# Half chunks as filler behind both products of a level of a delta-rule inversion, with the second factor transposed from the first

### Which function is being tuned?

```python
kb = k * beta[..., None]
a_strict = jnp.where(strict, jnp.einsum("bhnid,bhnjd->bhnij", kb, k) * decay, 0.0)
eye = jnp.eye(c, dtype=f32)
t_mat = lax.linalg.triangular_solve(eye + a_strict, jnp.broadcast_to(eye, a_strict.shape),
                                    left_side=True, lower=True)
u = jnp.einsum("bhnij,bhnjd->bhnid", t_mat, v * beta[..., None])
w = jnp.einsum("bhnij,bhnjd->bhnid", t_mat, kb * jnp.exp(gc)[..., None])
```

### Which lines change?

The unit of filling becomes half a chunk, one row block of 128 tokens: all counts of the plan are doubled, and `fill` runs one row block at a time. In the levels a half chunk stands behind Y2, behind every dU, and behind a new step `tr`, where before one whole chunk stood behind dT (behind dU64 in group 0, and none there in group 1). The product dT and its subtraction are gone: from the second level on T is the transpose of U as the level before left it, made behind Y on TensorE and copied by VectorE before U's next update. Behind wT, u0 and S stands half a chunk each. In group 1 one chunk less stands behind gcb (8 instead of 9), one behind PT (none before), and half a chunk behind o (two chunks before).

```diff
@@ -70,36 +70,35 @@
 GLA_STEPS = (["small", "cw", "smallT", "blrT", "gc", "gkT", "bqT", "bkT", "lv_eye"]
              + [f"lv{b}" for b in LEVELS] + ["kd", "bS", "bo0", "bo1", "obT0", "obT1"])
 GDN_STEPS = (["zqT", "zkT", "zvT", "gcb", "ssq", "ktok", "vtok", "khT", "A", "PT", "Y1"]
-             + [f"{w}{b}" for b in LEVELS[1:-1] for w in ("Y", "dU", "dT")]
-             + ["Y64", "dU64", "wT", "u0", "S", "v1", "oi", "o", "oaT"])
+             + ["Y2", "dU2"] + [f"{w}{b // d}" for b in LEVELS[2:] for w, d in (("Y", 1), ("tr", 2), ("dU", 1))]
+             + ["wT", "u0", "S", "v1", "oi", "o", "oaT"])
 STEPS = GLA_STEPS + [f"{s}.{g}" for g in range(NG) for s in GDN_STEPS]
 
 FIRST_BLOCKS = 2
 SPAN_BLOCKS = [7, 4 + PRE, 1 + NC]
+LEVEL_FILL = {"Y2": 1, "dU2": 1, **{f"{w}{b // d}": 1 for b in LEVELS[2:] for w, d in (("tr", 2), ("dU", 1))}}
 SPANS = [
-    {"small": 1, "smallT": 0, "cw": 1, "blrT": 2, "gc": 1, "gkT": 4, "bkT": 2, "lv_eye": 2, "lv1": 2, "lv2": 1,
-     "lv4": 2, "lv8": 1, "lv16": 2, "lv32": 1, "lv64": 2, "kd": 1, "bo1": 3},
+    {"small": 2, "smallT": 0, "cw": 2, "blrT": 4, "gc": 2, "gkT": 8, "bkT": 4, "lv_eye": 4, "lv1": 4, "lv2": 2,
+     "lv4": 4, "lv8": 2, "lv16": 4, "lv32": 2, "lv64": 4, "kd": 2, "bo1": 6},
 ] + [
     {f"{k}.0": v for k, v in
-     {"gcb": 9, "ssq": 2, "vtok": 1, "khT": 1, "PT": 1, "dT2": 1, "dT4": 1, "dT8": 1, "dT16": 1, "dT32": 1,
-      "dU64": 1, "wT": 1, "o": 3}.items()},
+     {"gcb": 18, "ssq": 4, "vtok": 2, "khT": 2, "PT": 2, **LEVEL_FILL, "wT": 1, "u0": 1, "S": 1, "o": 5}.items()},
     {f"{k}.1": v for k, v in
-     {"gcb": 9, "ssq": 1, "vtok": 1, "khT": 1, "PT": 0, "dT2": 1, "dT4": 1, "dT8": 1, "dT16": 1, "dT32": 1,
-      "wT": 1, "o": 2}.items()},
+     {"gcb": 16, "ssq": 2, "vtok": 2, "khT": 2, "PT": 2, **LEVEL_FILL, "wT": 1, "u0": 1, "S": 1, "o": 1}.items()},
 ]
 
 
 def fillers():
 
     out = {s: [] for s in STEPS}
-    q = FIRST_BLOCKS * BCH
+    q = FIRST_BLOCKS * BCH * NM
     for span, blocks in zip(SPANS, SPAN_BLOCKS):
-        assert sum(span.values()) == blocks * BCH, span
+        assert sum(span.values()) == blocks * BCH * NM, span
         for s in STEPS:
             n = span.get(s, 0)
             out[s] = out[s] + list(range(q, q + n))
             q += n
-    assert q == len(BLOCKS) * BCH
+    assert q == len(BLOCKS) * BCH * NM
     return out
 
 
@@ -314,7 +313,7 @@
                 return "Y", g * 6 + LEVELS.index(int(base[1:]))
             if base in ("Y1",) or base[:2] == "dU":
                 return "U", g * 7 + (1 if base == "Y1" else LEVELS.index(int(base[2:])) + 1)
-            if base[:2] == "dT":
+            if base[:2] == "tr":
                 return "T", g * 6 + LEVELS.index(int(base[2:])) + 1
             if base[:2] == "lv":
                 return "attn_tmp", (1 if base == "lv_eye" else LEVELS.index(int(base[2:])) + 2)
@@ -351,7 +350,7 @@
 
         def chunks_before(i):
 
-            return FIRST_BLOCKS * BCH + sum(len(FILL[s]) for s in STEPS[:i])
+            return FIRST_BLOCKS * BCH + sum(len(FILL[s]) for s in STEPS[:i]) // NM
 
         class Splitter:
 
@@ -1129,14 +1128,14 @@
                 stt(units(T_["T"]), units(T_["gB"]), -1.0, idb, ALU.mult, ALU.add).then_inc(sem("T"), 1)
                 for i, b in enumerate(LEVELS[1:]):
 
+                    if i:
+                        result(f"tr{b // 2}" + s)
+                        dve.wait_ge(sem("T"), 6 * g + i)
+                        nc.vector.tensor_copy(T_["T"], pair(f"tr{b // 2}" + s)).then_inc(sem("T"), 1)
+                        sp_.rest()
                     result(f"dU{b}" + s)
-                    if b != 64:
-                        result(f"dT{b}" + s)
                     dve.wait_ge(sem("U"), 7 * g + i + 1)
                     tt(T_["U"], T_["U"], pair(f"dU{b}" + s), ALU.subtract).then_inc(sem("U"), 1)
-                    if b != 64:
-                        dve.wait_ge(sem("T"), 6 * g + i + 1)
-                        tt(T_["T"], T_["T"], pair(f"dT{b}" + s), ALU.subtract).then_inc(sem("T"), 1)
                     sp_.rest()
                 result("oi" + s)
                 tt(units(T_["inter"], GH), units(pair("oi" + s)[:, 0:512], GH),
@@ -1334,30 +1333,32 @@
                 if i >= 2:
                     wait(pe, drained(STEPS[i - 2]))
 
-            def chunk(x, m_banks, lhs, k0, start, stop):
-
-
-                pe.wait_ge(sem("w_lo"), x + 1)
+            def chunk(x, m_banks, lhs, k0, start, stop, rows=range(NM)):
+
+
+                if 0 in rows:
+                    pe.wait_ge(sem("w_lo"), x + 1)
                 wh, wl = w_hi[x % NSPLIT], w_lo[x % NSPLIT]
-                for m in range(NM):
+                for m in rows:
                     for k in range(CT):
                         cs, ms = slice(k * CB, (k + 1) * CB), slice(m * P, (m + 1) * P)
                         mm(m_banks[m], lhs[0][:, k0 + k, ms], wh[:, cs], start=(start and k == 0), stop=False)
                         mm(m_banks[m], lhs[0][:, k0 + k, ms], wl[:, cs], start=False, stop=False)
                         i = mm(m_banks[m], lhs[1][:, k0 + k, ms], wh[:, cs], start=False,
                                stop=(stop and k == CT - 1))
-                i.then_inc(sem("chunk"), 1)
-
-            def project(x):
+                if NM - 1 in rows:
+                    i.then_inc(sem("chunk"), 1)
+
+            def project(x, rows=range(NM)):
 
                 b, h = divmod(x, BCH)
-                if h == 0 and b >= 2:
+                if h == 0 and b >= 2 and 0 in rows:
                     pe.wait_ge(sem("z"), b - 1)
-                chunk(x, (bank(2 * (b % 2)), bank(2 * (b % 2) + 1)), (hTh, hTl), h * CT, h == 0, h == BCH - 1)
+                chunk(x, (bank(2 * (b % 2)), bank(2 * (b % 2) + 1)), (hTh, hTl), h * CT, h == 0, h == BCH - 1, rows)
 
             def fill(step):
-                for x in FILL[step]:
-                    project(x)
+                for q in FILL[step]:
+                    project(q // NM, (q % NM,))
 
             pe.wait_ge(sem("ident"), 1)
             for m in range(NM):
@@ -1533,13 +1534,12 @@
                     pe.wait_ge(sem("L"), 7 * g + j + 2)
                     pe.wait_ge(sem("U"), 7 * g + j + 1)
                     lvl(f"Y{b}", lambda o, u, sl: mm(o[:, sl], L[:, sl], T_["U"][:, sl], start=True, stop=True))
+                    if j:
+                        lvl(f"tr{b // 2}", lambda o, u, sl: tr(o[:, sl], T_["U"][:, sl], ident))
                     pe.wait_ge(sem("Y"), 6 * g + j + 1)
                     pe.wait_ge(sem("T"), 6 * g + j + 1)
                     lvl(f"dU{b}", lambda o, u, sl: mm(o[:, sl], T_["T"][:, sl], T_["Y"][:, sl], start=True,
                                                       stop=True))
-                    if b != 64:
-                        lvl(f"dT{b}", lambda o, u, sl: mm(o[:, sl], T_["Y"][:, sl], T_["T"][:, sl], start=True,
-                                                          stop=True))
                 pe.wait_ge(sem("U"), 7 * g + 7)
                 pe.wait_ge(sem("kbg"), g + 1)
                 pe.wait_ge(sem("kdec"), g + 1)
```

### Where does the old version spend its time?

One profiled execution on the slowest core, in us unless ns is written; L12 is line 12 of the kernel. 1 busy time (PEld: TensorE's weight loads), 2 busy tenths in 40 slices (PEclk: granted clock), 3 DMA queues, 4 the chain that ended last, 5 costly groups with the idle time before them and its releaser, 6 DMA issues.

```text
span 2090.4 us, 21286 instructions
## 1 busy us (share of the span) xinstructions
PE 1926.0 (92%) x8774; PEld 1263.9 (60%) x8774; DVE 638.4 (31%) x674; ACT 427.5 (20%) x431; POOL 177.3 (8%) x212
## 2 busy tenths in 40 slices
PE   5999889999988899997999999999999999999996
PEld 4677767887777788886455435553555445543552
DVE  3256747434643455533011111111011101111112
ACT  3343345223432333342000000000000000000001
POOL 4000041410141100000000000000000000000000
PEclk8999989999989999997999999999999999999998
DMA  6344434423431355656788988898889988898885
GB/s 188 121 161 141 145 118 135 133 76 120 138 125 61 87 182 186 217 190 252 291 343 351 422 355 356 352 421 356 354 359 376 401 354 353 358 422 354 354 361 213
DMA packets 117375, 537.22 MB, mean 257 GB/s; under 512 B 5628, under 2 KB 5692, under 8 KB 100044
## 3 DMA queue, kind: packets, MB, share of 16 engines
q1 hardware_dynamic: 116592, 534.80, 65.9%
q0 software_dynamic: 736, 1.74, 0.4%
HBM read 534.42 MB, written 2.10 MB: 257 GB/s over the span
## 4 chain that ended last, share of the span: by engine, by line
PE 82%; DVE 6%; DMA 4%; ACT 3%; issue 3%; POOL 1%; SPq 0%; DVEq 0%; POOLq 0%; ACTq 0%
PE psum L1707 18%; PE psum L1735 11%; PE psum L1690 11%; PE psum L1345 10%; PE psum L1347 9%; PE psum L1346 9%; PE psum L1724 6%; DMA arena<-in_w 4%; DVE w_lo L924 2%; PE psum L1535 1%; ACT w_hi L671 1%; PE psum L1538 1%; PE psum L1541 1%; DMA arena<-in_w_in 1%; PE psum L1378 1%
## 5 line engine op out<-in xcount | busy, mean ns | idle before, releaser
L1707 PE MATMUL psum<-arena 128*64 128x512 f32 x2048 | 443.0, 593 | 12.1 <-DVE arena L1302 12.1
L924 DVE TENSOR_TENSOR w_lo<-arena,w_hi 128x2048 fp32r<-128x2048 f32 x120 | 276.8, 2308 | 347.0 <-ACT w_hi L671 340.7
L1345 PE MATMUL psum<-w_hi,hT_hi 128*128 128x512 f32 x832 | 341.9, 411 | 35.3 <-DVE w_lo L924 21.0
L1707 PEld LDWEIGHTS psum<-arena 128*64 128x64 f32 x2048 | 174.8, 137 | 270.0 <-issue 270.0
L1347 PE MATMUL psum<-w_hi,hT_lo 128*128 128x512 f32 x832 | 336.1, 404 | 0.0
L1346 PE MATMUL psum<-w_lo,hT_hi 128*128 128x512 f32 x832 | 335.9, 404 | 0.0
L671 ACT ACTIVATE w_hi<-arena 128x2048 fp32r<-128x2048 f32 x120 | 229.3, 1913 | 318.7 <-PE psum L1347 312.3
L1735 PE MATMUL psum<-arena 128*64 128x512 f32 x1024 | 237.1, 611 | 26.7 <-issue 12.6
L1690 PEld LDWEIGHTS psum<-arena 128*128 128x128 f32 x1024 | 225.9, 311 | 11.8 <-POOL arena L649 6.2
L1690 PE MATMUL psum<-arena 128*128 128x128 f32 x1024 | 224.6, 381 | 6.1 <-POOL arena L649 6.1
L1345 PEld LDWEIGHTS psum<-w_hi,hT_hi 128*128 128x128 f32 x832 | 161.2, 194 | 77.5 <-DVE w_lo L924 17.2
(11 more groups left out here) (325 smaller groups left out, 1210.2 us busy)
## 6 DMA issues: line engine op xcount, KB each, us to landing
arena<-in_w SPq DMA_DIRECT2D x192, 2048.0 KB, 15.2
arena<-in_w_in SPq DMA_DIRECT2D x88, 1024.0 KB, 5.0
arena<-in_w_out SPq DMA_DIRECT2D x16, 1024.0 KB, 5.2
arena<-in_w_oa SPq DMA_DIRECT2D x8, 1024.0 KB, 5.1
arena<-in_w_ob SPq DMA_DIRECT2D x8, 1024.0 KB, 5.2
arena<-in_x SPq DMA_DIRECT2D x4, 1024.0 KB, 7.7
out_y<-arena SPq DMA_DIRECT2D x2, 1024.0 KB, 4.0
arena<-in_norm_final POOLq DMA_DIRECT2D x1, 1024.0 KB, 5.3
```

What stands on the lines that cost most here:

```text
L924: tt(w_lo[x % NSPLIT], ringA[:, x % RING_A, :], w_hi[x % NSPLIT].bitcast(F32), ALU.subtract)\
L1345: mm(m_banks[m], lhs[0][:, k0 + k, ms], wh[:, cs], start=(start and k == 0), stop=False)
L1707: i = mm(bank(w)[e * CAP:(e + 1) * CAP, :], xeT[:, h * HT + k, e * CAP:(e + 1) * CAP], ringM[:, (j + e) % RING_M, k * CB:(k + 1) * CB], st ...
```

### How fast was the old version?

| | us |
|---|---|
| time before, median of 3 runs | 2086.9 (2085.53 to 2087.71) |
| profiled execution, span from first to last instruction | 2090.4 |
| TensorE products busy in the span | 1926.0 (92%) |
| VectorE busy | 638.4 (31%) |
| ScalarE busy | 427.5 (20%) |
| mean granted TensorE clock | 0.971 |

### What was predicted before the run?

TensorE was taken to set the pace, its total work unchanged, so only idle and slow-clock time could change. Terms +2.1 - 1.4 - 9.0 + 0.7 = -7.6 gave 2079.3 us, range 2064 to 2089.

### Faster or slower?

New time over old: 1.0069, so slower.

| | before | after |
|---|---|---|
| time, median of 4 runs, us | 2086.22 (2085.03 to 2087.71) | 2101.39 (2100.99 to 2101.9) |
| ratio to before, 95% interval | | 1.0069 (1.0055 to 1.0083) |
| span of the profiled execution, us | 2090.4 (second trace: 2084.7) | 2099.9 |

The change makes the kernel 15.2 us slower.

The account below looks back on a forecast made before the run.

Parts of the forecast that it names:

- when T is there, and the level at full clock: Levels from the second on: T there 8.3 us after Y's start, level 13.05 us; first level 9.4.
- a time near 2062 us: Levels: time named for the case that VectorE copies T ahead of the split.
- the work of a transpose: Levels: a transpose takes a product's place, TensorE's total work stays; old wait 1.1 us goes, one of 1.8 comes.
- the clock: Levels: counted without clock loss; a fall behind the longer wait was named only as a risk, about 2099 us.
- the sum: Whole kernel: +2.1 - 1.4 - 9.0 + 0.7 = -7.6 us, so 2079.3 us.
- the strongest way to the other side: Levels: longer wait lets the clock fall, two more microseconds in each of ten, about 2099 us; slower had chance 0.14.
- the moves of fillers outside the levels: Behind wT, behind gcb, from PT to wT and in the tail: fillers cover waits or leave the chain.
- -1.4 behind wT: Group 0, behind wT: the fillers cover waits, -1.4 us.
- -9.0 from one chunk less behind gcb of group 1: Group 1, behind gcb: with eight chunks instead of nine ssq starts about 9 us earlier.
- the levels' own growth of 2.1: Group 0, first Y to wT: 9.4 + 5 x 13.05 = 74.6 us against 72.5, +2.1.
- its +0.7: Group 1, 613.8 to wT: GpSimd stall and slow Y1, Y2 vanish, half chunks added; 83.4 us against 82.7.
- gains 3 and loses about 3: Tail: gains 3 us and loses about 3 to a wait before oaT at a slower clock.

Follow-up runs that it names:

- second trace: The kernel before, unchanged, run and profiled once more: 2086.88 us, ratio 1.0002 (0.9991 to 1.0014), span 2084.7 us.

### Why was the forecast wrong?

The forecast was 2079.3 us, 7.6 below the kernel before; the change measured 2101.39 us against 2086.22, a ratio of 1.0069 (1.0055 to 1.0083).

**Main cause.** In VectorE's order the copy of T stands behind the split of the next chunk, and the split needs ScalarE's high half, which comes after ScalarE's copy of Y. The result of the transpose lies in PSUM, yet T is ready only 8.3 us after Y's start, and TensorE waits 2.74 us in each of ten levels. Behind that wait the granted clock falls to 1.2 GHz for part of seven of the ten. The twelve levels take 163.6 us; with the copy of T put ahead of the split, and nothing else changed, they take 119.5 us, all at the full clock, and the kernel takes 2059.71 us, 0.9873 of the kernel before (0.9856 to 0.9889). Of the 44.1 us between the two, 29.8 come with the wait at the full clock (ten levels of 13.04 instead of 10.06: 2.74 of wait, and 0.24 more in the update behind it) and 14.3 are slow clock. That an engine takes its instructions strictly in order is also what the Trainium skill states for ScalarE and VectorE (page "TensorE: Matmul & The Clock Gate", section "Architectural detail: the array is 16× 32×32, not 1× 128×128"); the trace agrees: VectorE stood idle for 6.24 us ahead of the split, with the copy behind it.

**Right: when T is there, and the level at full clock.** The prediction read from the profile that the split comes ahead of the copy of T, that T is there 8.3 us after Y's start, and so that a level takes 13.05 us; at the full clock it is 13.03 to 13.04. It gave 9.4 us for the first level; it is 9.43. For a copy of T ahead of the split it named a time near 2062 us; that order measured 2059.71.

**Wrong: the work of a transpose.** The prediction took a transpose for as long as the product it replaces, so TensorE's work for unchanged and the wait for 1.8 us. The eight transposes take 0.87 us, a product of eight units 1.78; the trace of before has such steps at 0.87 us already, for the transposes of k and v (x8). At the full clock this costs nothing, since the update starts when T is there; the spared 0.9 us goes into the wait, 2.74 instead of 1.8 us. Whether the clock would have held behind 1.8 us was not tried.

**Wrong: the clock.** This is the largest of the steps that failed: corrected alone, it turns the sum from -7.6 to +6.7. The prediction let the levels run at the full clock and named the fall of the clock behind the longer wait only as the strongest way to the other side, 2099 us. It is what came, but that 2099 lies so near the 2101.39 is in part luck: it put two more microseconds on each of ten levels, 20 in all, where the fall cost 14.3 (8.65 us in group 0 and 5.67 in group 1), and the moves of fillers, below, gave 9.8 less than it counted. With the copy of T early but delayed by repeated copies, so that the wait was 2.79 us without the split in it, nine of ten levels fell to 0.79 to 0.88 of the clock and the kernel took 2104.05 us, 1.008 of before (1.0055 to 1.0105). With a wait of 1.07 us made in the same way all ten kept clock 1.00 and the kernel took 2072.43 us, 0.9919 (0.988 to 0.9959; beside these two runs the kernel before took 2089.64). So the loss follows the length of the wait, whatever ends it. The longer wait is also a larger share of its level; these runs do not separate the two.

**Wrong in size: the moves of fillers outside the levels.** In the sum they stood at -11.8 us: -1.4 behind wT, where group 0's inversion ends, -9.0 from one chunk less behind gcb of group 1, -1.4 from PT to wT of group 1 once the levels' own growth of 2.1 is taken out of its +0.7, and nothing for the tail from wT to oaT of group 1. Alone, with the levels of before, they gave 2084.08 us, 0.9986 (0.9977 to 0.9996), 2 us. In the order of the kernel the steps ahead of the levels of a group are gcb, ssq, A, PT and Y1; Y2 opens the levels and wT follows them. The traces show:

- ssq of group 1 comes 7.4 us earlier after oaT of group 0, or 8.1, by which trace of the kernel before is taken, not 9.0.
- From the start of ssq to the end of the product A 1.8 us are given back, which the sum had at nothing: the products of ssq run 5.2 us instead of 3.5.
- From there to Y2 0.3 us are won, where the sum had 8.8 us in place of 10.8: it counted the new chunk (5.6 us) and Y1 (3.2), but not the product PT ahead of them, 1.8 us of TensorE. The filler added in the last level costs 0.7, as it had it.
- Behind wT of group 0 the time grows by 0.5 us at the same clock instead of shrinking by 1.4. With the moved fillers it was 33.3 us at clock 1.00 in three traces and 34.8 to 35.8 at 0.90 to 0.95 in three others; the kernel before has 32.86 at 1.00 and 34.37 at 0.95.
- The tail of group 1 went as forecast, "gains 3 and loses about 3": it is 3.1 us shorter, and oaT and the fillers right behind it lose 2.9 to 3.5 at a clock of 0.64 to 0.69 over 12 us, where the kernel before has 1.00.

What is left between these steps and the 2 us is not assigned. Two readings were off by 0.1 us or less and change nothing: ssq starts 9.7 us after 577.64, not 9.8, and the levels of group 0 took 72.57, not 72.5.

**The sum.** -7.6 as forecast, +14.3 for the clock, +9.8 for the moves (2.0 instead of 11.8) make +16.5; measured are +15.2. In the single traces the stages outside the levels scatter by 3 us from one execution to the next, so the remaining 1.3 us is not assigned.

**What the idea was worth.** With the second factor still a product, half chunks in the levels (behind Y and behind that product) and the moved fillers gave 2068.94 us, 0.9913 (0.9897 to 0.993): no wait in a level of 10.98 us. The transpose in place of the product is worth another 9 us, down to 2059.71, once its copy is early.

### What carries over to other kernels?

When a result gets a new reader on the critical path, look at what stands ahead of its drain in the order of the draining engine: background work that was harmless ahead of an update with slack (the split ahead of U -= dU) becomes the critical path ahead of a copy that TensorE waits for. Price a wait on TensorE twice, once as time and once as the clock that may be lost behind it; here ten waits of 2.74 us made the levels 30 us longer and the slow clock another 14, while ten waits of 1.07 us made them 13 us longer (66.25 and 66.26 us against 59.73 a group) and cost no clock. Take the time of a transpose from a transpose in the trace, not from a product of the same shape.

### What was not expected of the hardware?

A wait of 1.07 to 1.11 us, once in levels of 11.4 to 12.35 us, left the granted clock at 1.00 in every level that began at the full clock and had its filler, while one of 2.74 to 2.79 us, once in levels of 13 us, let it fall in seven and nine of ten. A level with such a wait took 13.0 to 13.1, 14.4 to 14.7 or 15.9 to 16.0 us with the same instructions of TensorE, and which of the three came differed between levels of one execution; the update behind the wait took 2.02, about 3.4 or 3.75 us.

Eight transposes of 128 x 128 in fp32 are eight passes in 0.87 us, eight products of the same size sixteen passes in 1.78 us.
